# A streaming-encoder layer: row squares moved from GpSimd to ScalarE and VectorE, and the first v/k weights loaded in two halves

## What was changed

ScalarE squares two tiles of x at a time (four squares of 128 x 640 into four places), VectorE adds the later three to the first, and GpSimd keeps neither. The sum stays in two halves, so each row mean is two matmuls that add up. The first v/k weights come as two loads, the second behind the second tile of x. The row means move from ahead of the last two q steps to between them.

```diff
+KV_LOADS = [(0, 0, KV_COLS // 2), (0, KV_COLS // 2, KV_COLS)] + [(step, 0, KV_COLS) for step in range(1, KV_STEPS)]
...
                 sp.dma_start(xt[:, begin:end, :], x_turned[begin // 2][:, tiles, :]).then_inc(x_loaded[n], 16)
-                if begin % 2 == 0:
-                    load_kv(begin // 2)
+                load_kv(n)
                 if begin < 2:
                     load_half(begin)
...
-                if k % 2 == 0:
-                    pe.wait_ge(kvlo_ready, k // 2 + 1)
+                if k == 1 or k % 2 == 0:
+                    pe.wait_ge(kvlo_ready, k // 2 + 2)
...
                     kv_step(k + 1)
+                    q_step(k)
                     if k == KT - 2:
                         row_means()
-                    q_step(k)
                     q_step(k + 1)
...
-                pe.wait_ge(summed, KT - 1)
+                pe.wait_ge(summed, KT // 2 - 1)
                 for n, (begin, end) in enumerate(SUMMED):
                     at = TH + NC + 2 * n
-                    mm = nc.tensor.matmul(bank[:, SCORE_BANK, at:at + 2], square_sum[:, begin:end], shares[:, :], start=True, stop=True)
+                    for k in range(2):
+                        mm = nc.tensor.matmul(bank[:, SCORE_BANK, at:at + 2], square_sum[:, k, begin:end], shares[:, :],
+                                              start=k == 0, stop=k == 1)
...
+            def square(step):
+
+                A.activation(squares[step], xt[:, 2 * step:2 * step + 2, :], ACT.Square).then_inc(squared, 1)
...
                 elif k % 2 == 1:
-                    split_kv_hi(k // 2)
+                    split_kv_hi(k // 2 + 1)
                     split_hi(k // 2)
+                if k % 2 == 1:
+                    square(k // 2)
...
+            def add_squares(step):
+
+                dve.wait_ge(squared, step + 1)
+                if step > 1:
+                    dve.wait_ge(summed, step - 1)
+                V.tensor_tensor(square_sum, square_sum, squares[step], ALU.add).then_inc(summed, 1)
...
                 elif k % 2 == 1:
-                    split_kv_lo(k // 2)
+                    split_kv_lo(k // 2 + 1)
+                    if k == KT - 1:
+                        add_squares(KT // 2 - 2)
                     split_lo(k // 2)
+                    if k == KT - 1:
+                        add_squares(KT // 2 - 1)
+                    elif k > 3:
+                        add_squares(k // 2 - 1)
...
-                if k == 0:
-                    G.tensor_tensor(square_sum, xt[:, 0, :], xt[:, 0, :], ALU.mult).then_inc(squared, 1)
-                    continue
-                if k > 1:
-                    pool.wait_ge(summed, k - 1)
-                G.tensor_tensor(square, xt[:, k, :], xt[:, k, :], ALU.mult).then_inc(squared, 1)
-                pool.wait_ge(squared, k + 1)
-                G.tensor_tensor(square_sum, square_sum, square, ALU.add).then_inc(summed, 1)
```

More of the change, by code:

```diff
@@ L214, in build_program @@
     tanh_wide = gates[:, :, :].rearrange("p k n -> p (k n)").rearrange("p (t n) -> p t n", t=NT)
-    square, square_sum = (gates[:, :, :].rearrange("p k n -> p (k n)")[:, n * TH:(n + 1) * TH] for n in range(2))
+    square_sum = gates[:, :, :].rearrange("p k n -> p (k n)")[:, 0:2 * TH].rearrange("p (k n) -> p k n", k=2)
     x_rows = sb("x_rows", [P, NT, D])
@@ L238, in build_program @@
     raw_loaded = [sem(f"raw_loaded{n}") for n in range(RAW)]
-    kv_loaded = [sem(f"kv_loaded{n}") for n in range(KV_STEPS)]
+    kv_loaded = [sem(f"kv_loaded{n}") for n in range(len(KV_LOADS))]
     kvhi_ready, kvlo_ready = sem("kvhi_ready"), sem("kvlo_ready")
@@ L280, in build_program, with kv_part @@
     halves = (slice(0, PIECE // 2), slice(PIECE // 2, PIECE))
+    squares = [square_sum] + [home[:, 0:2 * TH].rearrange("p (k n) -> p k n", k=2) for home in (
+        x_rows[:, 0, :], x_rows[:, 1, :], probs[:, :, :, :].rearrange("p a c n -> p (a c n)"))]
+    def kv_part(ring, n):
+        step, begin, end = KV_LOADS[n]
+        return ring[:, step, begin:end]
     def job_bank(j):
@@ L322, in load_half, with load_kv @@
                 sp.dma_start(w_raw[:, 0, halves[h]], pieces[0][:, halves[h]]).then_inc(half_loaded[h], 16)
-            def load_kv(step):
-                sp.dma_start(kv_raw[:, step, :], kv_pieces[step]).then_inc(kv_loaded[step], 16)
+            def load_kv(n):
+                step, begin, end = KV_LOADS[n]
+                sp.dma_start(kv_part(kv_raw, n), kv_pieces[step][:, begin:end]).then_inc(kv_loaded[n], 16)
             def load(p):
@@ L623, in split_half_hi, with split_kv_hi @@
                 A.activation(w_hi[:, 0, halves[h]], w_raw[:, 0, halves[h]], ACT.Copy).then_inc((half_hi_ready, whi_ready)[h], 1)
-            def split_kv_hi(step):
-                act.wait_ge(kv_loaded[step], 16)
-                A.activation(kv_hi[:, step, :], kv_raw[:, step, :], ACT.Copy).then_inc(kvhi_ready, 1)
+            def split_kv_hi(n):
+                act.wait_ge(kv_loaded[n], 16)
+                A.activation(kv_part(kv_hi, n), kv_part(kv_raw, n), ACT.Copy).then_inc(kvhi_ready, 1)
+            def square(step):
+                A.activation(squares[step], xt[:, 2 * step:2 * step + 2, :], ACT.Square).then_inc(squared, 1)
             def split_hi(p):
@@ L736, in _ @@
                 A.activation(h_hi[:, k, :], xt[:, k, :], ACT.Copy, scale=gpre[:, k:k + 1]).then_inc(hhi_ready, 1)
-                if k == 0:
-                    split_kv_hi(0)
                 if k < 2:
+                    split_kv_hi(k)
                     split_half_hi(k)
                 elif k % 2 == 1:
-                    split_kv_hi(k // 2)
+                    split_kv_hi(k // 2 + 1)
                     split_hi(k // 2)
+                if k % 2 == 1:
+                    square(k // 2)
             for j, (kind, tile, first, n) in enumerate(JOBS):
@@ L807, in split_half_lo, with split_kv_lo @@
                                 ALU.subtract).then_inc((half_lo_ready, wlo_ready)[h], 1)
-            def split_kv_lo(step):
-                dve.wait_ge(kvhi_ready, step + 1)
-                V.tensor_tensor(kv_lo[:, step, :], kv_raw[:, step, :], f(kv_hi[:, step, :]), ALU.subtract).then_inc(kvlo_ready, 1)
+            def split_kv_lo(n):
+                dve.wait_ge(kvhi_ready, n + 1)
+                V.tensor_tensor(kv_part(kv_lo, n), kv_part(kv_raw, n), f(kv_part(kv_hi, n)), ALU.subtract).then_inc(kvlo_ready, 1)
+            def add_squares(step):
[3 more added lines that the diff above has]
+                V.tensor_tensor(square_sum, square_sum, squares[step], ALU.add).then_inc(summed, 1)
             def split_lo(p):
@@ L1000, in _ @@
                                        ALU.subtract).then_inc(hlo_ready, 1)
-                if k == 0:
-                    split_kv_lo(0)
                 if k < 2:
+                    split_kv_lo(k)
                     split_half_lo(k)
                 elif k % 2 == 1:
-                    split_kv_lo(k // 2)
+                    split_kv_lo(k // 2 + 1)
+                    if k == KT - 1:
+                        add_squares(KT // 2 - 2)
                     split_lo(k // 2)
+                    if k == KT - 1:
+                        add_squares(KT // 2 - 1)
+                    elif k > 3:
+                        add_squares(k // 2 - 1)
             for j, (kind, tile, first, n) in enumerate(JOBS):
@@ L1101, in _ @@
                           ).then_inc(twin_ready, 1)
-            for k in range(KT):
-                pool.wait_ge(x_loaded[max(n for n, (begin, _) in enumerate(X_PARTS) if begin <= k)], 16)
-                if k == 0:
-                    G.tensor_tensor(square_sum, xt[:, 0, :], xt[:, 0, :], ALU.mult).then_inc(squared, 1)
-                    continue
-                if k > 1:
-                    pool.wait_ge(summed, k - 1)
-                G.tensor_tensor(square, xt[:, k, :], xt[:, k, :], ALU.mult).then_inc(squared, 1)
-                pool.wait_ge(squared, k + 1)
-                G.tensor_tensor(square_sum, square_sum, square, ALU.add).then_inc(summed, 1)
             pool.wait_ge(xms_ready, 1)
```

## What the kernel has to compute

```python
h = rms_norm(x, norm_pre[i])
proj = jnp.einsum('bsd,de->bse', h, w_in[i])
xa, b_gate, c_gate, z_a, q, k, v, z_b, g_a, g_b = jnp.split(proj, SPLIT_POINTS, axis=-1)
u_a = b_gate * causal_depthwise_conv(c_gate * xa, conv_w[i]) * jax.nn.silu(z_a)
y_a = jnp.einsum('bsc,cd->bsd', u_a, w_proj_a[i])
u_b = sliding_window_attention_with_sinks(q, k, v, sinks[i]) * jax.nn.silu(z_b)
y_b = jnp.einsum('bsc,cd->bsd', u_b, w_proj_b[i])
merged = jax.nn.sigmoid(g_a) * y_a + jax.nn.sigmoid(g_b) * y_b
out = jnp.einsum('bsd,de->bse', merged, w_out[i])
x = x + rms_norm(out, norm_post[i])
```

## Baseline

| | before |
|---|---|
| time, median of 3 (lowest, highest) | 297.71 us (297.59, 298.24) |
| profiled execution | 298.09 us |
| its span, slowest core | 296.5 us |
| PE busy | 282.4 us (95%), 1900 instructions |
| DVE busy | 195.8 us (66%) |
| ACT busy | 157.7 us (53%) |
| POOL busy | 19.1 us (6%), 27 instructions |

### One profiled run, no edit

One profiled execution on the slowest core, in us unless ns is written; L12 is line 12 of the kernel. 1 busy time (PEld: TensorE's weight loads), 2 busy tenths in 40 slices (PEclk: granted clock), 3 DMA queues, 4 the chain that ended last, 5 costly groups with the idle time before them and its releaser, 6 DMA issues.

```text
span 296.5 us, 5532 instructions; the slowest of 8 cores (294.7 to 296.5 us)
## 1 busy us (share of the span) xinstructions
PE 282.4 (95%) x1900; PEld 262.1 (88%) x1900; DVE 195.8 (66%) x266; ACT 157.7 (53%) x283; POOL 19.1 (6%) x27
## 2 busy tenths in 40 slices
PE   7699998999999999999999999999989999999990
PEld 6699998999999999999999988888878888888880
DVE  2699788767875657898674777557392586288142
ACT  3665675456384245747617587674934435625110
POOL 2586000000000000000000000000000000000000
PEclk9799999999999999999999999999999999999998
DMA  7995956888958532774763377496164759532022
GB/s 112 318 317 196 237 188 170 213 219 211 324 158 221 177 113 81 203 221 146 207 197 85 98 219 214 136 238 185 50 207 147 191 178 275 172 98 81 0 74 72
DMA packets 15291, 51.50 MB, mean 174 GB/s; under 512 B 1824, under 2 KB 2080, under 8 KB 15264
## 3 DMA queue, kind: packets, MB, share of 16 engines
q1 hardware_dynamic: 15120, 51.12, 59.2%
q10 hardware_dynamic: 144, 0.02, 0.0%
HBM read 50.09 MB, written 1.05 MB: 172 GB/s over the span
## 4 chain that ended last, share of the span: by engine, by line
PE 85%; DVE 4%; ACT 3%; issue 3%; DMA 2%; DVEq 0%; SPq 0%; POOLq 0%; ACTq 0%
PE bank L362 80%; PE bank L482 2%; DMA w_raw<-pieces 2%; DVE w_lo L817 2%; PE bank L495 1%; ACT w_hi L635 1%; PE bank L518 1%; ACT keys L693 1%; DVE keys L962 1%; ACT queries L704 0%; ACT probs L652 0%; DVE x_rows L1086 0%; DVE w_lo L806 0%; DVE gates L923 0%; DVE gate_b L978 0%
## 5 line engine op out<-in xcount | busy, mean ns | idle before, releaser
L635 ACT ACTIVATE w_hi<-w_raw 128x1024 fp32r<-128x1024 f32 x87 | 88.4, 1053 | 75.4 <-PE bank L362 64.2
L362 PE MATMUL bank<-h_hi,w_hi 128*128 128x256 f32 (+1 forms) x384 | 109.9, 286 | 3.5 <-DVE w_lo L806 2.8
L817 DVE TENSOR_TENSOR w_lo<-w_raw,w_hi 128x1024 fp32r<-128x1024 f32 x87 | 105.7, 1240 | 11.0 <-ACT w_hi L635 10.8
L362 PE MATMUL bank<-h_lo,w_hi 128*128 128x256 f32 (+1 forms) x384 | 108.8, 283 | 0.0
L362 PE MATMUL bank<-h_hi,w_lo 128*128 128x256 f32 (+1 forms) x384 | 108.8, 283 | 0.0
L362 PEld LDWEIGHTS bank<-h_hi,w_hi 128*128 128x128 f32 x384 | 73.6, 192 | 4.3 <-issue 4.1
L362 PEld LDWEIGHTS bank<-h_hi,w_lo 128*128 128x128 f32 x384 | 73.6, 192 | 0.0
L362 PEld LDWEIGHTS bank<-h_lo,w_hi 128*128 128x128 f32 x384 | 73.6, 192 | 0.0
L362 PE MATMUL bank<-w_hi,ua_hi 128*128 128x512 f32 (+1 forms) x72 | 26.7, 371 | 0.0
L362 PE MATMUL bank<-w_hi,ua_lo 128*128 128x512 f32 (+1 forms) x72 | 26.4, 366 | 0.0
L362 PE MATMUL bank<-w_lo,ua_hi 128*128 128x512 f32 (+1 forms) x72 | 26.3, 366 | 0.0
(11 more groups left out here) (122 smaller groups left out, 335.1 us busy)
## 6 DMA issues: line engine op xcount, KB each, us to landing
w_raw<-pieces SPq DMA_DIRECT2D x87, 512.0 KB, 5.5
gate_b<-kv_pieces SPq DMA_DIRECT2D x4, 256.0 KB, 9.0
x_rows<-x_own SPq DMA_DIRECT2D x2, 512.0 KB, 7.4
out<-x_rows SPq DMA_DIRECT2D x4, 256.0 KB, 2.8
stage<-x_turned SPq DMA_DIRECT2D x3, 320.0 KB, 9.9
w_raw<-pieces SPq DMA_DIRECT2D x2, 256.0 KB, 6.9
gpost<-norm_post SPq DMA_DIRECT2D x1, 512.0 KB, 9.3
stage<-x_turned SPq DMA_DIRECT2D x2, 160.0 KB, 4.8
```

Source lines behind the costliest of these rows:

```text
L362: mm = nc.tensor.matmul(dst, s, v, start=first and n == 0, stop=last and n == 2, skip_group_check=shared)
L635: A.activation(w_hi[:, p % RING, :], w_raw[:, p % RAW, :], ACT.Copy).then_inc(whi_ready, 1)
L817: V.tensor_tensor(w_lo[:, p % RING, :], w_raw[:, p % RAW, :], f(w_hi[:, p % RING, :]), ALU.subtract).then_inc(wlo_ready, 1)
```

## A guess before measuring

TensorE was taken to set the time, busy 282.4 of 296.5 us. Terms -0.4 - 0.3 + 0.56 + 0.4 gave about +0.3, less something for a start that may gain more: 297.6 us, no change, range 295.7 to 298.7.

## Measured

Change in run time: -0.41%.

The changed kernel takes 296.86 us (median of 6 runs) against 297.79 us of the kernel before in the same runs: ratio 0.9959, 95% interval 0.9941 to 0.9978, about 1.2 us faster by the ratio (0.9 by the medians). In one of the six runs, of 312.99 us, two cores of one die show a lower granted clock, and the ratio leaves it out.

What follows compares the result with a forecast made beforehand.

Steps and rivals of the forecast that it cites:

- The half load: Start of the first q step: half of a 256 KB weight load moves behind the q weights' transfer, taking 0.4 us off.
- The strongest way to the other side: TensorE's idle time before 10.07 shrinks, sparing the low clock of 10 to 15 us: 1.7 us more, time 295.6 us.
- Better feeding: TensorE's matmuls before the row means: VectorE gets ahead without GpSimd's squares, an estimated 0.3 us gained.
- Twice the row-mean matmuls: On TensorE's own path the row means become twice as many matmuls, adding 0.56 us.
- The wait for GpSimd's power: Before the spread: only 1.4 us of matmuls cover mean and power, so TensorE waits 0 to 0.9 us, about 0.4.
- Everything later shifts with it: After the first 32 us: everything later hangs on the spread and shifts with it; about +0.3 us by the sum.

## Looking back

### Why the prediction was near and its reasons were not

The forecast was 297.6 us and "no change" beside "faster" as the likeliest; the kernel takes 296.86 us, ratio 0.9959. The range held the time, but the main cause of the gain is one that the prediction did not contain.

**The main cause: where VectorE's program ends.** The prediction said that everything counts in the first 32 us and that the rest shifts with them. But the mean span of the cores fell by 1.68 us, and TensorE's last matmul ends only 0.16 us earlier; 1.15 us lie in the wait for the last store and 0.36 in the closing barrier. In the kernel before, VectorE comes to its 572nd and last instruction while the last store runs, and a load of 8 KB of program code is set off there. The store's last packets start when that load ends: on the slowest core the store's last landing comes at 295.85 us, the others by 294.30. The change gives VectorE ten instructions more, so the load falls ahead of the store, and the wait on the slowest core falls from 3.5 to 1.9 us. The kernel before with ten VectorE operations that do nothing, and none of the change, takes 296.84 us (ratio 0.9961); the changed kernel with 118 such operations, which put the load back on the store, takes 298.16 us (ratio 1.0011). On code loading the Trainium skill, in "Runtime: NRT & Kernel Launch", section "Instruction fetch mechanics", says that an engine's sequencer fetches its blocks by a DMA queue of its own and that the cost of a block boundary is mostly hidden. The trace agrees that code comes in by queues apart from the data's; whether each engine has its own it doesn't show, since queue 14 carries 11 loads within the span of the slowest core, and VectorE's 572 instructions reach a new block five times (at the 60th and every 128th from there). That the cost is hidden did not hold at this store, whose wait on the slowest core was 1.6 us longer than after the change.

**The closing barrier** fell from 0.64 to 0.28 us with GpSimd's program, but not because GpSimd has less to do: in the kernel before with ten operations more on VectorE, 16 more memsets on GpSimd did the same (0.61 to 0.29 us), and that kernel, with none of the change, takes 296.33 us (ratio 0.9940). Why the number of GpSimd's instructions matters there was not tried.

**The half load, forecast at -0.4 us off the start, is not seen in the time.** On six cores the first q step (TensorE's first 12 matmuls with the q weights) starts at 9.4 us on average instead of 9.87, as forecast, and on two at 7.1 and 7.5. But the half load is not shown to do this: the kernel before with idle operations on VectorE and GpSimd, which loads these weights whole, starts it at 9.36 on average and on one core at 7.22. And an early start is not time gained. On the core that starts at 7.52, TensorE waits 0.17, 0.79, 0.70 and 1.33 us for the next operands, and its row means come at 27.73, no earlier than on the core that starts at 9.94 (27.75). With the v/k weights in one load and the same number of VectorE instructions, the ratio is 0.9972 (0.9961 to 0.9983) against 0.9959 (0.9941 to 0.9978): not to be told from nothing.

**The strongest way to the other side** was a start so early that the low clock of 10 to 15 us is spared, worth 1.7 us more. That happened on the two early cores: they were granted 1.00 there, against 0.66 to 0.76 on the six others. It brought them nothing, because they waited for operands instead. The higher clock can pay where the operands are ready: with the v/k weights in one load and two idle operations, a core that starts at 9.29 with 1.00 granted has its row means at 26.26 us, and the six cores with a lower clock have theirs at 26.86 to 28.46. But the slowest of eight cores sets the time.

**Better feeding, forecast at -0.3 us, came to more.** Without GpSimd's squares two h_lo, the low parts of x, take 1.00 us instead of 2.10 on VectorE, and on the slowest core TensorE runs its 126 matmuls up to the row means without a release in between. Before, the row means came at 27.01 with two q steps left, of which one takes about 1.5 us (half of 2.97); so one q step later they would have come at 28.5, and now they come at 27.32. Start and feeding together are 1.2 us, against a forecast of 0.7. With the v/k weights in one load and the squares moved as in the change, the row means come at 27.12 and, with two idle operations, 27.28, so all of it is there without the half load. The Trainium skill, in "SBUF — State Buffer", section "SBUF: two separate sides", describes a pair of ports that VectorE and GpSimd lock against each other; the halved times of VectorE beside an idle GpSimd agree with it.

**Twice the row-mean matmuls, forecast at +0.56 us,** are 0.67 (1.23 against 0.56 us).

**The wait for GpSimd's power, forecast at 0 to 0.9 us, likely 0.4, is zero, by luck.** The power is GpSimd's step from the row means to the reciprocal root, which the spread over the tokens needs. VectorE pauses about 0.4 us at its 60th instruction, where a block of code begins; in the changed kernel this falls between the mean and the next w_lo (the low part of a weight), so the power starts 0.23 us ahead of w_lo (29.56 and 29.79) and takes 0.87 us. The changed kernel with four idle VectorE operations at the start moves the pause: the power starts 0.21 us behind w_lo, takes 1.74 us, TensorE waits 0.79 us, and the kernel takes 297.64 us (ratio 0.9990).

So the spread starts 0.41 us earlier (30.55 to 30.14), where the forecast's terms made it 0.3 later. "Everything later shifts with it" failed too: of the 0.41 us, 0.16 are left at the last matmul. On the slowest cores the three w_lo that stood ahead of the spread (28.26 to 31.74) now end at 33.29, which is 2.7 us after the spread's start (30.57) instead of 0.9 (30.82), and the scaling on VectorE comes behind them. That this is the reason is not shown. From the spread to the last matmul it is 257.97 us before and 258.22 after; where w_lo follows the mean at once, it is 258.07 in the changed kernel with four idle operations, which agrees, but 258.37 in the one with the v/k weights whole, which does not.

### What to carry to other kernels

Compare two kernels by marks on every core, the last matmul's end, the last vector operation and the end of the last wait among them, before the gain is put down to what was edited. A kernel within 0.5% of another may differ only in where its engines' code blocks begin: the same kernel with a few idle operations on one engine is the control, and where a code load meets the last store, such operations can be a gain in themselves (0.39% here). An earlier start of TensorE pays only as far as the next operands are ready too.

### What the runs showed of the hardware that was not expected

- A load of 8 KB of code during the last store held up one of the store's landings by 1.55 us (295.85 against 294.30); its record was 1.6 us long, against 0.3 us when it ran alone (1.0% of sixteen engines over 2 us).
- VectorE's code comes in blocks of 128 instructions: the load fell on the store with 572 and with 700 instructions, and not with 580, 582 or 586; on the slowest core of the kernel before, loads of 8 KB start at 85.66, 140.25 and 201.29 us, 0.08 to 0.56 us after its 188th, 316th and 444th instruction. At the 60th and the 572nd, 512 apart, VectorE can stand still for about 0.4 us with nothing to wait for.
- GpSimd's power on 128x3 takes 0.87 us when it starts 0.2 us ahead of a VectorE w_lo of 128x1024, and 1.74 us when it starts 0.2 us behind one.
- Ten operations of 128x1 in VectorE's idle time made an 8-core kernel of 298 us faster by 0.39% (0.9961), and with 16 memsets on GpSimd by 0.60% (0.9940).
